# Sample attention in five stages per pair: value products moved behind the scores, and the turned probabilities shared between ScalarE and VectorE

**Trace summary.** How to read it: one execution, slowest core, us unless ns; L and a number is a source line. 1 busy time by engine, 2 the same in 40 slices (tenths; PEclk the granted TensorE clock), 3 DMA queues, 4 the chain that set the end, 5 groups by cost and what they waited for, 6 DMA issues and landing times. The chain is left out here.

```text
span 2876.8 us, 46535 instructions
## 1 busy us (share of the span) xinstructions
PE 2651.5 (92%) x16904; PEld 2237.7 (78%) x16924; DVE 1819.5 (63%) x2686; ACT 1199.9 (42%) x2255; POOL 1072.5 (37%) x850
## 2 busy tenths in 40 slices
PE   8999999888886899999999999998887869999997
PEld 8999869655544699998699997795654547999975
DVE  6776364479883487663697653734898634877536
ACT  4554233354443355542455532433544423555323
POOL 3555631241102155555355564302401111555633
PEclk9999999999988999999999999998998979999999
DMA  4333442400223313334523334423002223233344
GB/s 130 88 95 102 140 161 85 157 1 1 111 76 125 103 48 99 87 103 143 164 81 95 87 110 146 149 71 147 1 19 93 90 111 103 71 91 87 110 147 143
DMA packets 239764, 285.54 MB, mean 99 GB/s; under 512 B 12480, under 2 KB 205552, under 8 KB 233472
## 3 DMA queue, kind: packets, MB, share of 16 engines
q1 hardware_dynamic: 232704, 220.61, 25.2%
q0 software_dynamic: 6912, 62.92, 5.7%
HBM read 279.33 MB, written 3.88 MB: 98 GB/s over the span
## 5 line engine op out<-in xcount | busy, mean ns | idle before, releaser
L165 DVE TENSOR_TENSOR wlo<-raw,whi 128x1024 fp32r<-128x1024 f32 (+2 forms) x206 | 297.4, 1445 | 355.7 <-ACT whi L157 354.8
L157 ACT ACTIVATE whi<-raw 128x1024 fp32r<-128x1024 f32 (+2 forms) x206 | 215.2, 1047 | 464.6 <-PE ps L174 455.0
L936 PE MATMUL ps<-xth,pwh 128*128 128x296 f32 x1280 | 382.6, 299 | 4.4 <-ACT up L744 2.4
L938 PE MATMUL ps<-xth,pwl 128*128 128x296 f32 x1280 | 382.4, 299 | 0.0
L937 PE MATMUL ps<-xtl,pwh 128*128 128x296 f32 x1280 | 381.1, 298 | 0.0
L172 PE MATMUL ps<-whi,hth 128*128 128x512 f32 (+1 forms) x880 | 350.2, 398 | 9.2 <-DVE wlo L165 9.1
L174 PE MATMUL ps<-whi,htl 128*128 128x512 f32 (+1 forms) x880 | 347.1, 394 | 0.0
L173 PE MATMUL ps<-wlo,hth 128*128 128x512 f32 (+1 forms) x880 | 347.0, 394 | 0.0
L628 DVE TENSOR_TENSOR pwl<-wsum,pwh 128x512 fp32r<-128x512 f32 x240 | 183.1, 763 | 187.1 <-ACT pwh L624 183.8
L628 DVE TENSOR_TENSOR pwl<-raw,pwh 128x512 fp32r<-128x512 f32 x320 | 269.8, 845 | 11.2 <-ACT pwh L624 11.2
L878 POOL TENSOR_TENSOR wsum<-raw 128x512 f32<-128x512 f32 x80 | 104.3, 1304 | 442.3 <-DVE pwl L628 370.0
(11 more groups left out here) (445 smaller groups left out, 6555.3 us busy)
## 6 DMA issues: line engine op xcount, KB each, us to landing
raw<-in_ffn_w_in SPq DMA_DIRECT2D x176, 512.0 KB, 5.0
raw<-in_ffn_w_out SPq DMA_DIRECT2D x176, 512.0 KB, 3.3
raw<-in_w_o SPq DMA_DIRECT2D x16, 512.0 KB, 6.2
raw<-in_w_in SPq DMA_DIRECT2D x16, 507.0 KB, 3.8
gb<-in_ln_g SPq DMA_DIRECT2D x6, 512.0 KB, 5.9
gb<-in_ln_b SPq DMA_DIRECT2D x6, 512.0 KB, 7.0
raw<-in_w_in SPq DMA_DIRECT2D x8, 338.0 KB, 3.8
x<-in_x_prompt SPq DMA_DIRECT2D x3, 512.0 KB, 6.9
```

Of the source, the lines that this page charges most:

```text
L157: e.activation(dst, T.raw[:, s, 0:width], ACT.Copy).then_inc(S.hi_done, 1)
L165: e.tensor_tensor(w_lo, T.raw[:, s, 0:width], w_hi.bitcast(F32), ALU.subtract).then_inc(S.split_done, 1)
L936: e.matmul(out, w_hi, block_b(0, q, k), start=k == 0 and opens, stop=False, skip_group_check=not opens)
L938: mm = e.matmul(out, w_lo, block_b(0, q, k), start=False, stop=k == K2 - 1, skip_group_check=not opens)
```

**Old kernel.**

| what | us |
|---|---|
| median of three runs | 2872.04 |
| the profiled execution, its own time | 2878.61 |
| its span | 2876.8 |
| TensorE busy in the span | 2651.5 |
| VectorE busy | 1819.5 |
| ScalarE busy | 1199.9 |
| GpSimd busy | 1072.5 |
| mean granted TensorE clock | 0.965 |

**Reference program.**

```python
# latent attention ("M"), per sequence: 64 rows = 8 heads x 8 tokens
s = (einsum('bqhr,bkr->bhqk', q_lat, c_kv) + einsum('bqhd,bkd->bhqk', q_pe, k_pe)) * scale
p = softmax(where(key_pos <= q_pos, s, -inf))
o_lat = einsum('bhqk,bkr->bqhr', p, c_kv)
# selected attention ("D"), per sequence
s = einsum('bqhd,bqkd->bqhk', q_a, k) * (A_HEAD_DIM ** -0.5)   # k, v: rows of the 256 chosen keys
p = softmax(where(valid, s, -inf))
o_a = einsum('bqhk,bqkd->bqhd', p, v)
...
x = layernorm(alpha * x + concat(o_a, o_b) @ w_o)
```

**Modification.** Each round of a stage now has five steps instead of four. In stage M the value products of the pair before all stand in the last step, behind the scores of the present pair and the first two turned latents of the next; its search steps stay in the first four. In stage D both halves of the scores stand in steps 0 and 1, all turned probabilities with them, the turned output of the pair before last in step 1, and the four turned key blocks of the next pair (all of them ahead now) alternate with the value products in steps 2 to 4. The maxima follow each half of the scores. ScalarE's exponential is in step 4 of M, behind the copy of one turned latent block (it had three before), and in step 2 of D. In D the copies of turned probabilities 0, 2 and 4 go to ScalarE and 1 and 3 to VectorE (before: 1 and 3 ScalarE, 0, 2 and 4 VectorE); key blocks of the first pair are copied by ScalarE and all later ones by VectorE (before: in turn).

```diff
--- before.py
+++ after.py
@@ -2598,34 +2598,36 @@
     flat = T.ps[:, :, :].rearrange("p b c -> p (b c)")
     stage = 1 if M else 2
     PAIRS = DEC_B // 2
-    STEPS = 4
     scale = 1.0 if M else D_SCALE
     rows_of = lambda b: slice(64 * b, 64 * b + 64)
 
 
 
-    TURN = [(0, 1), (2,), (3, 4), ()]
-    VALUES = [(), (0, 1), (2,), (3, 4)]
-    O_STEP = 3
+    STEPS = 5
+    if M:
+        TURN = [(0, 1), (2,), (3, 4), (), ()]
+        VALUES = [(), (), (), (), (0, 1, 2, 3, 4)]
+    else:
+        TURN = [(0, 1), (2, 3, 4), (), (), ()]
+        VALUES = [(), (), (0, 1), (2,), (3, 4)]
+    O_STEP = 1
 
     def turned_in(p, s):
+
+        if p >= PAIRS or not M or s > 1:
+            return []
+        return [("c", 8 * p + 4 + 2 * s + b) for b in range(2)]
+
+    def turned_ahead(p, s):
 
         if p >= PAIRS:
             return []
         if M:
-            return [("c", 8 * p + 4 + 2 * s + b) for b in range(2)] if s < 2 else []
-        return [("k", 4 * p + 2 + b) for b in range(2)] if s == 0 else []
-
-    def turned_ahead(p, s):
-
-        if p >= PAIRS:
-            return []
-        if M:
-            return {2: [("k", 2 * p + b) for b in range(2)], 3: [("c", 8 * p + b) for b in range(2)],
-                    4: [("c", 8 * p + 2 + b) for b in range(2)]}.get(s, [])
-        return [("k", 4 * p + b) for b in range(2)] if s == 3 else []
-
-    order = [j for s in range(2, 5) for j in turned_ahead(0, s)]
+            return {2: [("k", 2 * p + b) for b in range(2)], 4: [("c", 8 * p + b) for b in range(2)],
+                    5: [("c", 8 * p + 2 + b) for b in range(2)]}.get(s, [])
+        return {2: [("k", 4 * p), ("k", 4 * p + 1)], 3: [("k", 4 * p + 2)], 4: [("k", 4 * p + 3)]}.get(s, [])
+
+    order = [j for s in range(2, 6) for j in turned_ahead(0, s)]
     for p in range(PAIRS + 1):
         for s in range(STEPS):
             order += turned_in(p, s)
@@ -2634,11 +2636,11 @@
             if p > 1 and s == O_STEP:
                 order.append(("o", p - 2))
             order += turned_ahead(p + 1, s)
-        order += turned_ahead(p + 1, 4)
+        order += turned_ahead(p + 1, 5)
     order.append(("o", PAIRS - 1))
     jobs, na, nd = {}, 0, 0
     for q, j in enumerate(order):
-        who = {"c": "A", "k": "A" if M or j[1] % 2 == 0 else "D", "p": "A" if M or j[-1] % 2 else "D", "o": "A" if M else "O"}[j[0]]
+        who = {"c": "A", "k": "A" if M or j[1] < 4 else "D", "p": "A" if M or j[-1] in (0, 2, 4) else "D", "o": "A" if M else "O"}[j[0]]
         if who == "A":
             na += 1
         if who == "D":
@@ -2862,34 +2864,35 @@
             e.matmul(T.ps[:, 2, 0:DEC_T], sameT[0:DEC_T, n, :], upto[0:DEC_T, 0:DEC_T], start=False, stop=True)\
              .then_inc(S.rank_ps, 1)
 
-        for s in range(2, 5):
+        for s in range(2, 6):
             for j in turned_ahead(0, s):
                 turn(j)
         left_before(e)
         for p in range(PAIRS + 1):
             for s in range(STEPS):
-                if p < PAIRS and M:
+                if p < PAIRS and M and s < 4:
                     if s == 0:
                         rotary_scores(p)
                     latent_scores(p, s)
-                elif p < PAIRS and s % 2 == 0:
-                    head_scores(p, s // 2)
-                if p < PAIRS and s == 3:
+                elif p < PAIRS and not M and s < 2:
+                    head_scores(p, s)
+                if p < PAIRS and s == (3 if M else 1):
                     new_scores(p)
                 for j in turned_in(p, s):
                     turn(j)
                 if p > 0:
                     for g in TURN[s]:
                         turn_p(p - 1, g)
+                if p > 1 and s == O_STEP:
+                    turn_o(p - 2)
+                for j in turned_ahead(p + 1, s):
+                    turn(j)
+                if p > 0:
                     for g in VALUES[s]:
                         values(p - 1, g)
-                if p > 1 and s == O_STEP:
-                    turn_o(p - 2)
-                if M and p == PAIRS and s == 1:
+                if M and p == PAIRS and s == 2:
                     turn_same()
-                for j in turned_ahead(p + 1, s):
-                    turn(j)
-            for j in turned_ahead(p + 1, 4):
+            for j in turned_ahead(p + 1, 5):
                 turn(j)
         if M:
             rank_same()
@@ -2971,30 +2974,29 @@
                         pt_out(e, p - 1, g, "A")
                 if p > 1 and s == O_STEP:
                     latents(p - 2) if M else mix_out(e, p - 2)
-                for j in turned_ahead(p + 1, s):
+                ahead_keys = turned_ahead(p + 1, s)
+                if M and s == 4:
+                    key_out(e, ahead_keys[0], "A") if ahead_keys else None
+                if p < PAIRS and s == (4 if M else 2):
+                    e.wait_ge(S.nmax_done, p + 1)
+                    if p > 0:
+                        e.wait_ge(S.bank_ps, jobs[("p", p - 1, 4)][0] + 1)
+                        e.wait_ge(S.rinv_done, 2 * p)
+                    for half, c in enumerate((slice(0, 1024), slice(1024, SKEYS))):
+                        e.activation(Pb[:, c], flat[:, c], ACT.Exp, bias=st[:, 1:2], scale=scale,
+                                     accum_out=st[:, 8 + half:9 + half]).then_inc(S.exp_done, 1)
+                for j in ahead_keys[1 if M and s == 4 else 0:]:
                     key_out(e, j, "A")
-                if not M and p == PAIRS and s == 2:
+                if not M and p == PAIRS and s == 1:
 
                     e.wait_ge(S.v_done, 15)
                     split_ahead[0](e)
-                if M and p == PAIRS and s == 1:
+                if M and p == PAIRS and s == 2:
                     e.wait_ge(S.same_ps, 1)
                     e.activation(sameT[:, 0:HPAST // P, :].rearrange("p c q -> p (c q)"), flat[:, 0:HPAST], ACT.Copy)\
                      .then_inc(S.same_out, 1)
                     e.activation(sameT[0:DEC_T, HPAST // P, :], T.ps[0:DEC_T, 2, 0:P], ACT.Copy).then_inc(S.same_out, 1)
-            if p == PAIRS:
-                continue
-            ahead_keys = turned_ahead(p + 1, 4)
-            for j in ahead_keys[:1]:
-                key_out(e, j, "A")
-            e.wait_ge(S.nmax_done, p + 1)
-            if p > 0:
-                e.wait_ge(S.bank_ps, jobs[("p", p - 1, 4)][0] + 1)
-                e.wait_ge(S.rinv_done, 2 * p)
-            for half, c in enumerate((slice(0, 1024), slice(1024, SKEYS))):
-                e.activation(Pb[:, c], flat[:, c], ACT.Exp, bias=st[:, 1:2], scale=scale,
-                             accum_out=st[:, 8 + half:9 + half]).then_inc(S.exp_done, 1)
-            for j in ahead_keys[1:]:
+            for j in turned_ahead(p + 1, 5):
                 key_out(e, j, "A")
         if M:
             latents(PAIRS - 1)
@@ -3112,14 +3114,18 @@
                 if p > 0:
                     for g in TURN[s]:
                         pt_out(e, p - 1, g, "D")
-                if p > 0 and s == 1:
+                if p > 0 and s == (1 if M else 0):
                     weight_sum(p - 1)
                 if p > 1 and s == O_STEP and not M:
                     mix_out(e, p - 2)
                 if p < PAIRS:
-                    for g in ((s - 1,) if s > 0 else ()) if M else ((0, 1) if s == 2 else ()):
+                    for g in ((s - 1,) if 0 < s < 4 else ()) if M else ((0, 1), (2, 3), (), (), ())[s]:
                         part_max(p, g)
-                if M and p < PAIRS - 1:
+                if p < PAIRS and s == (4 if M else 1):
+                    if M:
+                        part_max(p, 3)
+                    whole_max(p)
+                if M and p < PAIRS - 1 and s < 4:
                     for _ in range(4):
                         step()
                 if M and p == PAIRS - 1 and s == 2:
@@ -3128,10 +3134,6 @@
                     key_out(e, j, "D")
                 if not M and p == PAIRS and s == 3:
                     split_ahead[1](e)
-            if p < PAIRS:
-                for g in (3,) if M else (2, 3):
-                    part_max(p, g)
-                whole_max(p)
             if p > 0:
                 output(p - 1)
         if M:
```

**Forecast.** The prediction took TensorE's idle time for exponential and key copies to bound stage D, VectorE's search mostly stage M. Gains of 14 us a layer, 28 for two, gave 2872 - 28 = 2844; less 2 us gain, 2846 us, between 2834 and 2859.

**Effect.** Faster: a run takes 1.4% less time than it did.

The changed kernel takes 2831.24 us (median of four runs, 2830.4 to 2836.72) against 2873.61 us before in the same comparison: ratio 0.9856, 95% interval 0.9834 to 0.9879, so 42 us less. The forecast was 2846 us between 2834 and 2859: right in direction, outside its range.

What follows compares the result with a forecast made beforehand.

Steps and rivals of the forecast that it cites:

- Pairs 1 and 2 come round in 13 to 15 us instead of 17: Stage D, middle pairs: shorter rounds were to save 5 us a layer, about 2 of them lost again.
- Last pair and tail: 5 us: End of stage D, the last pair and what follows it: 5 us saved a layer.
- About 2 are lost again because the last pages are asked for: Stage D: pages asked for at 2329 reach the stack copy when key turns want them, costing about 2 us a layer.
- Keys copied by ScalarE no longer queue behind the bias: Stage D, first pair: with both score halves together, next scores begin at about 2314 instead of 2320, saving 6 us.
- I count M as nothing: Stage M, mostly paced by VectorE's search: small losses and about 3 us back in the last pair, counted as zero.
- The late latent copy: Stage M: a 0.59 us copy slips behind the exponential with its turn, costing about 1.1 us for three pairs.
- I take 2 us off the gain for bank waits: Whole kernel: an allowance of 2 us for waits on banks, taken off the 28 us gain.

**Why the prediction was wrong.**

The mechanism was right, that useful work fills TensorE's idle time in stage D, and one term was too small: the gain in stage D (the selected attention of the sample group, once per layer) was put at 14 us a layer and measured 21.3 and 23.8 us (80.2 to 58.9 and 82.6 to 58.8). The sum had no term for work that runs faster once the gap ahead of it is gone.

The main cause of the measured 42 us is that stage D's value products and next keys now stand in the time in which TensorE used to wait for the exponential, with the key copies on an engine that is free to make them. That saves twice: idle time, and half-speed time behind it. With nothing moved, but the idle time of the kernel before filled with useless turns (transposes), D took 71.2 us in both layers at a granted clock of 1.00 (before: 82.5 us at 0.78 in the second), and the kernel took 21 us less. From there to the 58.9 us of the changed kernel are 12.3 us a layer more.

Step by step, first and second layer. The last two columns split the measured change into TensorE's idle and busy time, both read from windows of the two traces; the work is the same, so less busy time is faster work:

| stretch of stage D | forecast, us | measured, us | of it idle | of it busy |
|---|---|---|---|---|
| to the first scores of pair 1 | -6 | -7.1 and -8.9 | -6.7 and -6.7 | -0.4 and -2.2 |
| pair 1 | -5 for pairs 1 and 2, and 2 of them lost again | -5.1 and -5.8 | -3.7 and -3.3 | -1.4 and -2.5 |
| pair 2 | | 0.0 and -1.2 | -0.8 and -0.3 | +0.7 and -0.9 |
| last pair and tail | -5 | -9.0 and -7.9 | -2.9 and -2.8 | -6.2 and -5.1 |
| stage D | -14 | -21.3 and -23.8 | -14.0 and -13.1 | -7.3 and -10.6 |

The forecast 14 us is close to the idle part alone, partly by luck: it had less than the idle time of the pairs and more than that of the tail. What it lacked is the busy part, most of it in the tail.

- "Pairs 1 and 2 come round in 13 to 15 us instead of 17": this is where the sum failed first. The prediction had read that first scores take 1.98 us behind an idle gap and 1.09 us later, and did not take the faster work into its rounds, although the new order closes the gap. Pair 1 comes round in 10.96 us in both layers, its first scores in 1.09 us.
- "Last pair and tail: 5 us" failed in the same way. The stretch took 28.9 and 27.8 us before and 19.9 us in both layers after. The granted clock of its last turned probabilities and value products in the first layer was 0.66 before and 1.00 after (windows of TensorE, before and then after):

```profile
944.46:955.20 10.74, 8.12 (x87) 6.49 (x87) 3.91 (x9) 3.53 (x7) 0.00 (x0) 0.66 0.01 2
```

```profile
925.70:933.15 7.45, 5.33 (x87) 4.21 (x87) 3.63 (x8) 3.83 (x8) 0.00 (x0) 1.00 0.01 2
```

On TensorE's clock the Trainium skill, "TensorE: Matmul & The Clock Gate", section "What's actually happening", says that "the default state is throttled, and activity releases the throttle". These rows agree, and so does the kernel that was made faster by useless turns.
- "About 2 are lost again because the last pages are asked for", that is, the loads of the last pair's keys and values hold up pair 2: the wait is real, the size was half. The request follows the first pair's values, and the first copy of the loaded keys into their stack, on GpSimd, comes 6.6 us behind it, the next 3.1 us after that; the forecast counted the first and not the second. Without these loads pair 2's round took 12.3 us in place of 16.5, so they cost 4.2 us a layer. It is the one stretch in which the change gains next to nothing.
- "Keys copied by ScalarE no longer queue behind the bias": right, and worth more than the forecast had it, which left the new sharing of copies as a detail of the first pair. With both kinds of copies shared as before and the new order kept, the kernel kept only 17 us of gain (ratio 0.994) and D took 73.6 and 69.6 us; TensorE waited 3.5 us for a key copy on VectorE behind the bias, and 3.3 and 2.5 us for key copies on ScalarE behind the exponential. The order and the key copies need each other: the order with the old copies took 6.7 and 13.0 us off D, the new key copies in the old order 2.4 and 4.9 us, and both together 21.3 and 23.8 us. The copy behind the 3.3 us wait began at 894.13 us, where the exponential ahead of it on ScalarE ended. The Trainium skill, "Perfetto Trace Analysis", section "Tensor Engine Instruction (MATMUL, LD_WEIGHTS)", calls ScalarE, VectorE and GpSimd "strict FIFO"; the trace agrees for ScalarE. The copies of the turned probabilities, which both engines shared already and the change only swaps, hardly matter: with them alone put back the ratio stayed at 0.985.
- "I count M as nothing", M being the latent attention stage ahead of D: borne out within the scatter. Stage M took 100.6 and 101.3 us before, 101.7 and 100.4 after, and with stage M's old order and the new stage D the ratio was 0.985 against 0.9856. The late latent copy does delay the rounds: the first layer's pairs 0 to 2 came round in 22.6, 24.4 and 22.8 us before and 24.0, 25.9 and 23.8 us after; the last pair and the rest, free of value products ahead of its scores, give most of it back (30.8 to 28.0 us).
- Not in the forecast at all: the mix (output projection) behind stage D starts at a higher clock, its second product taking 0.4 us in place of 0.63, and is 1.5 and 0.8 us shorter.
- "I take 2 us off the gain for bank waits": such waits are there. In each layer's stage D TensorE still waits 1.0 and 0.8 us for copies of turned probabilities; they are inside the figures above.

Still open is part of the 12 us that the new key copies alone gained in the old order: the trace shows 7 us of it in stage D, and the interval of that ratio reaches from 7 to 17 us.

**What to carry to other kernels.**

Work moved into a gap is worth the gap and the half-speed time behind it: when an order closes the idle time ahead of a group, cost that group by its duration at full clock, which the same trace shows elsewhere. When a turn needs the bank of the turn before last, ask for each copy what stands in front of it on its engine; a reordering on TensorE can lose more than half of its worth if copies that it needs stay behind an exponential (here 17 us were left of 42). A stage that speeds up leaves its loads less time to arrive, so the next wait can be for them: count every load of a group, not the first alone.

**What the runs showed of the hardware that was not expected.**

Useless work made the kernel faster: 128 more turns in each stage D, put where TensorE idled in the kernel before, took 21 us off the whole. The order of the real work was unchanged, and the granted clock of the second layer's stage D rose from 0.78 to 1.00.

The clock at the end of stage D differed for the same instructions: from the last pair's scores to the mix 19.9 us in both layers of the changed kernel, and 21.9 and 21.8 us with stage D alone changed. The fall came behind a wait of 1.65 us for the exponential that both kernels have, and after it the same 64 value products took 3.68 us in place of 2.09. First from the changed kernel, then from the one with stage D alone changed (timelines, TensorE, first layer):

```profile
925.73 1.06 PE L2819 MATMUL ps<-ident,DP 128*128 128x128 f32 x8 [1.65 <-ACT DP L2986]
...
929.41 2.09 PE L2836 MATMUL ps<-pg,DPT 128*64 128x64 f32 x64
```

```profile
926.07 1.06 PE L3433 MATMUL ps<-ident,DP 128*128 128x128 f32 x8 [1.65 <-ACT DP L3600]
...
930.57 3.68 PE L3450 MATMUL ps<-pg,DPT 128*64 128x64 f32 x64
```

It differed between the two layers of one execution too. In the changed kernel with its copies shared as before, the end of D took 21.6 us in the first layer and 19.5 us in the second, and these value products 3.69 and 2.08 us. What decides it stays open.

```profile
943.90 3.69 PE L2836 MATMUL ps<-pg,DPT 128*64 128x64 f32 x64
...
2359.80 2.08 PE L2836 MATMUL ps<-pg,DPT 128*64 128x64 f32 x64
```

And the clock fell without one long gap: in the changed kernel's pair 2, two waits of 1.25 and 2.44 us for stack copies, with 0.63 us of turns between, were enough for the next 32 value products to take 1.98 us, where pair 1's took 1.15 us.

```profile
2306.12 0.63 PE L2755 MATMUL ps<-ident,Dstack 128*128 128x128 f32 x4 [1.25 <-POOL Dstack L2363]
2309.19 1.09 PE L2755 MATMUL ps<-ident,Dstack 128*128 128x128 f32 x4 [2.44 <-POOL Dstack L2363]
2310.20 1.98 PE L2836 MATMUL ps<-pg,DPT 128*64 128x64 f32 x32
```
